# Blocks of branch B behind the first head of their tile, and an order of steps from durations of a trace, in an eight-core encoder block

## The chip, the cores and the metric

The kernel runs on all 8 cores of one Trainium2 chip. Each core computes one of the 8 sequences of the batch with its own copy of the weights, and no core waits for another. The metric is the device time in microseconds of the slowest core.

## The reference, cut to what matters

Per sequence of 4096 tokens of width 1024, with 16 meta tokens in front, one layer of

```
z      = rms_norm(h)                      # h = x with the meta tokens in front
y_a    = differential_attention(z)        # branch A: 4 heads of 2 x 64, all keys, ALiBi, two softmaxes, rms_norm
y_b    = windowed_gqa(z)                  # branch B: 8 heads, 2 kv heads, keys within 128 positions, sinks
merged = sigmoid(z @ Wga) * (y_a @ w_ba) + sigmoid(z @ Wgb) * (y_b @ w_bb)
h      = h + merged @ w_o
h      = h + (silu(n @ w_gate) * (n @ w_up)) @ w_down     # n = rms_norm(h), d_ff = 2816
out    = rms_norm(h)[16:]
```

## The kernel before, in words

The work has a first stage (norm of the input, projections to K, V, Q, all written to scratch in device memory; about the first 300 us) and a second one that is one long list of steps, `steps`, which a planner in the host program (`Order.build`) writes out. All five engine programs walk the same list, each takes from it what is its own, and semaphores tie them together. So the planner alone decides in which order TensorE, ScalarE (ACT), VectorE (DVE), GpSimd (POOL) and the DMA queues see their work.

The sequence is cut into 8 tiles T = 0 to 7 of 512 queries (the title's "tiles two to seven" are T = 1 to 6). For each tile `attention_tables` lists *visits* (scores, steps "s") and *pvs* (products with V, steps "v"):

- Branch A, the heads in the order HEADS = (3, 2, 1, 0). Head 3 and head 2 see nearly all 32 key blocks, head 1 up to 20, head 0 up to 8; keys beyond fall under the threshold THR. Each head has two passes (s = 0, 1). A visit computes up to four score tiles 128x512 in PSUM banks 0 to 3 (line 1074), ACT takes the exponential of each into one of 8 buffers Pt (line 1303; line 1306 for the diagonal blocks, after a DVE bias, line 1435), and four matmuls of 129 columns each multiply it with V (line 1113).
- Branch B: for the four query blocks i of the tile, 6 units each (two kv heads times three neighbour blocks). The bias goes in as a matmul with the identity (line 1084), the scores on top (line 1089), the exponential is line 1306, and the products with V are line 1126. DVE normalizes each half block (lines 1474 to 1481) into `ybb`. In this kernel the blocks of B stand at the end of each tile, behind head 0.
- After each head a chain "fin" 0 to 6 runs through DVE and POOL (reciprocals, two scalings, a sum, squares, a root, a last scaling into `ybf4`), then TensorE transposes the result ("yt", line 1150). A block of B is transposed by "bt" (line 1158). These transposes go in the order in which they were made, and the last product of block i of B waits for "bt" of block i - 2, as the two `ybb` buffers ask.
- The meta keys have a job per tile and branch: "mA" (line 1134) needs the queries of all four heads of the tile, "mB" (line 1142) those of branch B; ACT then writes PmA or PmB.

The rest of TensorE's work is *fill*: first the gates "G" (line 1167) of all tiles, which ACT writes out through four buffers `gst` to scratch; then for tile T - 1, while tile T is in attention: "Y" (line 1179: branch outputs times weights, 16 jobs, each closed by DVE line 1523 and each pair by a POOL addition, line 1710), "W" (line 1195, 8 jobs), the square of ACT, the root of POOL and the DVE scaling that make `hsb` (line 1537), "tr" (line 1205, transposes of a block, closed by DVE line 1543), "gu" (line 1216) and "dn" (line 1231). "Y" must wait for the last "bt" of its tile and for the last "dn" of the tile before; the first "W" for all POOL additions; the first "gu" for the last "tr". Fill jobs use banks 6 and 7 in turn, and "yt", "bt", "mA", "mB" go only between two jobs.

The planner keeps a clock for each engine and a table of when each result is ready, worked out from durations written into `emit`, `other` and `flush`. At each point it lists what could go next (a visit, a product, a transpose, a meta job, a fill step), takes those ready within 0.05 us of the earliest, and of these the first by kind, fill last. Only where fill is late against attention, `part[f] < share[a] - LEAD`, fill goes first; share and part run from T to T + 1 over a tile's attention and over its fill, so LEAD = 0.08 says that fill lags attention by 8% of a tile.

POOL's queue holds, in the same order, the loads of K at the end of each pass (for three passes on), of the next tile's queries of a head at the end of its second pass (lines 1614 to 1616), of V after the last product of a head (two heads on), and of branch B's queries (line 1619) when the tile ends. SP's queue loads weights, gates and x and stores gates and output.

The last 120 us or so are the fill of the last tile alone.

## Time and profile before

| | |
|---|---|
| median of 3 runs | 2497.41 us (2489.04 to 2554.64) |
| the profiled execution | 2500.12 us; span of its slowest core, core 0, 2498.6 us |
| spans of the 8 cores | 2478.0 to 2498.6 us |
| TensorE busy | 2388.4 us, 96% of the span |
| ACT, DVE, POOL busy | 1286.3, 1091.9, 497.2 us |

The profile is of one execution and of its slowest core. Busy TensorE time counts a matmul from its start to a modelled end, so short gaps between matmuls are inside it. Times in views are microseconds from the start of the span. "PEclk" is TensorE's granted clock: 1.00 is 2.4 GHz and 0.50 is 1.2 GHz.

### The profile page before, as it was taken

How to read it: one execution, taken by the hardware profiler on the slowest of the kernel's cores; microseconds unless marked ns; L12 is line 12 of the kernel's file. 1: busy time of each engine (PE TensorE's matmuls, PEld its weight loads, DVE VectorE, ACT ScalarE, POOL GpSimd, SP SyncE). 2: the span in 40 equal slices, each digit the busy share in tenths (PEclk: the TensorE clock that was granted, in tenths of full speed). 3: DMA queues.
4: the chain of work that ended last, by engine and by line, in shares of the span. 5: the costliest groups of instructions: out<-in, count | busy, mean ns of one | idle time of the engine just before them, and what ended most of it. 6: DMA issues, size and time to landing. Idle time of an engine off the chain costs nothing.

```text
span 2498.6 us, 55024 instructions; the slowest of 8 cores (2478.0 to 2498.6 us)
## 1 busy us (share of the span) xinstructions
PE 2388.4 (96%) x17232; PEld 1209.7 (48%) x17232; DVE 1091.9 (44%) x2218; ACT 1286.3 (51%) x2233; POOL 497.2 (20%) x710
## 2 busy tenths in 40 slices
PE   5999998899999999999999999999999999999898
PEld 3555444444455454554555455445544554554443
DVE  3444111013445564455445545554545455545532
ACT  2323264555565566655665565556555655664111
POOL 2112101022221321122112212220222122211200
PEclk9999999999999999999999999999999999999999
DMA  9889478965587463346435533553364336433452
GB/s 196 159 185 177 107 207 168 199 177 186 191 169 161 164 237 111 118 167 212 127 109 187 204 112 124 197 184 120 117 212 161 115 127 236 145 112 125 153 188 102
DMA packets 153374, 402.52 MB, mean 161 GB/s; under 512 B 16288, under 2 KB 58528, under 8 KB 151056
## 3 DMA queue, kind: packets, MB, share of 16 engines
q1 hardware_dynamic: 107136, 308.49, 37.7%
q0 software_dynamic: 45968, 90.51, 17.9%
q8 instruction: 160, 2.62, 0.4%
q14 instruction: 110, 0.90, 0.1%
HBM read 362.20 MB, written 88.64 MB: 180 GB/s over the span
## 4 chain that ended last, share of the span: by engine, by line
PE 87%; DMA 7%; DVE 2%; issue 2%; ACT 2%; POOL 0%; SPq 0%; DVEq 0%; ACTq 0%; POOLq 0%
PE psf L1216 25%; PE psf L1113 13%; PE psf L1231 12%; PE psf L1074 7%; PE psf L1167 7%; PE psf L1195 5%; PE psf L1179 4%; DMA g_scr<-gst 3%; PE psf L1034 2%; PE psf L1019 2%; PE psf L1007 2%; PE psf L1031 2%; PE psf L1084 2%; DMA Wqb<-w_qb 1%; PE psf L1126 1%
## 5 line engine op out<-in xcount | busy, mean ns | idle before, releaser
L1303 ACT ACTIVATE Pt<-psf,cst 128x512 bf16<-128x512 f32 x1160 | 722.3, 688 | 266.7 <-PE psf L1074 174.8
L1216 PE MATMUL psf<-mT,Wr 128*128 128x512 bf16 x2816 | 664.5, 381 | 6.8 <-DVE tg L1549 2.8
L1216 PEld LDWEIGHTS psf<-mT,Wr 128*128 128x128 bf16 x2816 | 254.8, 98 | 341.2 <-issue 84.6
L1113 PE MATMUL psf<-kvv,Pt 128*128 128x129 bf16 x5664 | 405.5, 221 | 10.5 <-ACT Pt L1303 5.0
L1113 PEld LDWEIGHTS psf<-kvv,Pt 128*128 128x128 bf16 x5664 | 354.4, 98 | 119.0 <-issue 43.8
L1306 ACT ACTIVATE Pt<-psf 128x512 bf16<-128x512 f32 x444 | 245.5, 599 | 256.4 <-DVE psf L1435 122.5
L1231 PE MATMUL psf<-Wr,hidT 128*128 128x512 bf16 x1408 | 332.9, 380 | 3.7 <-DVE yT L1515 1.9
L1435 DVE SCALAR_TENSOR_TENSOR psf<-wtab,psf 128x512 f32<-128x512 f32 x256 | 165.8, 689 | 221.5 <-PE psf L1074 221.4
L1167 PE MATMUL psf<-Zt,Wg 128*128 128x512 bf16 x1024 | 241.7, 385 | 11.5 <-ACT gst L1321 10.5
L1074 PE MATMUL psf<-qs,kvk 64*128 64x512 bf16 x708 | 218.4, 385 | 10.3 <-ACT Pt L1303 8.6
L1074 PE MATMUL psf<-qn,kvk 64*128 64x512 bf16 x708 | 218.7, 386 | 6.6 <-DMA kvk<-k_scr 4.4
L1339 ACT ACTIVATE tg<-psf 128x512 f32<-128x512 f32 x176 | 105.1, 597 | 206.7 <-PE psf L1216 205.8
L1549 DVE SCALAR_TENSOR_TENSOR tg<-tg,psf 128x512 f32<-128x512 f32 x176 | 120.4, 684 | 208.0 <-ACT tg L1339 207.6
L1231 PEld LDWEIGHTS psf<-Wr,hidT 128*128 128x128 bf16 x1408 | 126.1, 98 | 164.1 <-issue 38.2
L1553 DVE TENSOR_TENSOR hidT<-tg,psf 128x512 bf16<-128x512 f32 x176 | 121.0, 687 | 119.9 <-PE psf L1216 114.7
L1167 PEld LDWEIGHTS psf<-Zt,Wg 128*128 128x128 bf16 x1024 | 95.4, 99 | 134.1 <-issue 37.6
L1625 POOL DMA_DIRECT2D kvk<-k_scr x64 | 38.6, 604 | 594.5 <-PE psf L1074 589.3
L1570 POOL TENSOR_SCALAR stt<-stt 128x1 f32<-128x1 f32 (+1 forms) x97 | 22.7, 234 | 631.1 <-ACT junk L1347 295.8
L1321 ACT ACTIVATE gst<-psf 128x512 f32<-128x512 f32 x128 | 76.4, 597 | 128.0 <-PE psf L1167 84.5
L1179 PE MATMUL psf<-yT,Wr 128*128 128x512 bf16 x512 | 124.2, 379 | 5.5 <-DVE sgG L1523 3.8
L1523 DVE SCALAR_TENSOR_TENSOR sgG<-sgG,psf 128x512 f32<-128x512 f32 x128 | 87.5, 687 | 67.8 <-PE psf L1179 61.0
L1467 DVE SCALAR_TENSOR_TENSOR acc<-psf,cst,acc 128x129 f32<-128x129 f32 x224 | 63.1, 344 | 117.1 <-PE psf L1113 116.9
(127 smaller groups left out, 2265.6 us busy)
## 6 DMA issues: line engine op xcount, KB each, us to landing
Wr<-w_scr SPq DMA_DIRECT2D x316, 512.0 KB, 4.7
g_scr<-gst SPq DMA_DIRECT2D x128, 256.0 KB, 5.3
sgG<-g_scr SPq DMA_DIRECT2D x64, 512.0 KB, 10.2
w_scr<-w_units POOLq DMA_DIRECT2D x40, 512.0 KB, 16.9
kvv<-v_scr POOLq DMA_DIRECT2D x16, 1032.0 KB, 7.6
xt<-x SPq DMA_DIRECT2D x32, 512.0 KB, 8.8
kvk<-k_scr POOLq DMA_DIRECT2D x32, 512.0 KB, 6.1
h<-x SPq DMA_DIRECT2D x32, 512.0 KB, 7.1
```

The source lines that it names most:

```text
L1074: ins = pe.matmul(bank(u["bank"]), lhsT=KV_K[kp % 3][c * 64:(c + 1) * 64, at:at + 128], rhs=q[c * 64:(c + 1) * 64, h, :], start=True, stop ...
L1113: ins = pe.matmul(PS3[:, 4 + qb // 2, at:at + 129], lhsT=pt[:, qb * 128:(qb + 1) * 128], rhs=va, start=(x["first"] and qb in (0, 2)), stop ...
L1167: ins = pe.matmul(bank(rbank(name)), lhsT=Wg[:, c, br * 1024 + f * 128:br * 1024 + (f + 1) * 128], rhs=Zt[t][:, c, :], start=(c == 0), sto ...
L1179: ins = pe.matmul(bank(rbank(st)), lhsT=w[:, c * 512 + (f % 4) * 128:c * 512 + (f % 4 + 1) * 128], rhs=yT[:, br * 4 + c, :], start=(c == 0 ...
L1195: ins = pe.matmul(bank(rbank(name)), lhsT=mT[:, 4 * part + c, blk * 128:(blk + 1) * 128], rhs=w[:, c * 512:(c + 1) * 512], start=(part == ...
L1216: ins = pe.matmul(bank(rbank(name)), lhsT=w[:, c * 256 + f % 2 * 128:c * 256 + (f % 2 + 1) * 128], rhs=mT[:, c, :], start=(c == 0), stop=( ...
L1231: ins = pe.matmul(bank(rbank(name)), lhsT=hidT[:, f, blk * 128:(blk + 1) * 128], rhs=w[:, c * 512:(c + 1) * 512], start=(f == 0), stop=(f ...
L1303: act.activation(out=Pt[u["e"] % 8][:, :], in_=bank(u["bank"]), func=AF.Exp, scale=0.125, bias=cst[:, col:col + 1]).then_inc(a_p, 1)
L1306: act.activation(out=Pt[u["e"] % 8][:, :], in_=bank(u["bank"]), func=AF.Exp, scale=0.125).then_inc(a_p, 1)
L1435: ve.scalar_tensor_tensor(out=bank(u["bank"]), in0=wtab[:, off:off + 512], scalar=-8.0 * SLOPE_A[u["h"]], in1=bank(u["bank"]), op0=ALU.mul ...
L1549: ve.scalar_tensor_tensor(out=tg[f % 2][:, :], in0=tg[f % 2][:, :], scalar=1.0, in1=bank(rbank(gate)), op0=ALU.add, op1=ALU.mult).then_inc ...
L1553: ve.tensor_tensor(out=hidT[:, f, :], in0=tg[f % 2][:, :], in1=bank(rbank(up)), op=ALU.mult).then_inc(v_free, 1)
```

## The change

1. `BLOCKS_AT` says for each tile behind how many heads its blocks of B stand: behind the first (head 3) in tiles T = 1 to 6, still at the end in T = 0 and 7. The heads and the blocks become two inner functions, and what hung on "tile_end" for branch B's queries hangs on "blocks_end".
2. `LEADS` gives each tile its own lag of the fill: 0.14, 0.14, 0.10, 0.12, 0.12, 0.12, 0.06, 0.08 in place of 0.08.
3. The durations and latencies of the planner are others, most of them shorter by 0.03 to 0.3 us with a longer landing; the queries of each head are told ready 8 us after their pass (before: all of them 10 us after head 0's last pass), those of branch B 12 us after the blocks (before 25).
4. "Y" may start only after "yt" of the tile's head 0 (which the order of the transposes gave before). "mA" is listed at the end of head 0's last pass, "mB" at the end of the blocks.

No instruction is added or taken away; the steps are the same ones in another order.

```diff
-LEAD = 0.08
+LEADS = (0.14, 0.14, 0.1, 0.12, 0.12, 0.12, 0.06, 0.08)
 HEADS = (3, 2, 1, 0)
+BLOCKS_AT = (4, 1, 1, 1, 1, 1, 1, 4)
...
+    for T in range(8):
+        for hi in range(5):
+            if hi == BLOCKS_AT[T]:
+                blocks_of(T)
+            if hi < 4:
+                head_of(T, hi, HEADS[hi])
         visits[-1]["tile_end"] = True
...
-                    rd["b", u["e"]] = self.run("dve", [("s", u["pair"])], 0.65) + 0.15
+                    rd["b", u["e"]] = self.run("dve", [("s", u["pair"])], 0.6) + 0.18
...
-                        rd["p", u["e"]] = self.run("act", [need] + ([slot] if slot else []), 0.63 if wide else 0.56) + LAND
+                        rd["p", u["e"]] = self.run("act", [need] + ([slot] if slot else []), 0.57 if wide else 0.48) + 0.26
...
-        return {"yt": 0.33, "bt": 0.33, "tr": 0.6}.get(k, 0.867)
+        return {"yt": 0.225, "bt": 0.225, "tr": 0.45}.get(k, 0.864)
...
-            if "pass_end" in v and v["pass_end"][1:] == (0, 1) and v["T"] < 7:
-                rd["q", v["T"] + 1] = rd["qm", v["T"] + 1] = t + 10.0
-            if "tile_end" in v and v["T"] < 7:
-                rd["qb", v["T"] + 1] = t + 25.0
-                self.metas += [("mA", v["T"] + 1), ("mB", v["T"] + 1)]
+            if "pass_end" in v and v["pass_end"][2] == 1 and v["T"] < 7:
+                rd["q", v["T"] + 1, v["pass_end"][1]] = rd["qm", v["T"] + 1] = t + 8.0
+                if v["pass_end"][1] == HEADS[-1]:
+                    self.metas.append(("mA", v["T"] + 1))
+            if "blocks_end" in v and v["T"] < 7:
+                rd["qb", v["T"] + 1] = t + 12.0
+                self.metas.append(("mB", v["T"] + 1))
...
-                    rd["m"] = self.bank[b]
-                    rd["m", T] = rd["m"] = self.run("pool", ["m"], 1.3) + 0.1
+                    rd["m"] = self.bank[b] - 0.11
+                    rd["m", T] = rd["m"] = self.run("pool", ["m"], 1.22) + 0.3
...
-                self.bank[b] = rd["mT", st[1]] = self.run("dve", ["job"], 1.2) + LAND
+                self.bank[b] = rd["mT", st[1]] = self.run("dve", ["job"], 1.13) + 0.34
...
-            rd["sqa"] = self.run("act", [("W", T, blk)], 1.25) + 0.1
-            rd["rs", T, blk] = self.run("pool", ["sqa"], 1.0) + 0.1
+            rd["sqa"] = self.run("act", [("W", T, blk)], 1.15) + 0.17
+            rd["rs", T, blk] = self.run("pool", ["sqa"], 0.94) + 0.17
...
-            return ("bt", st[1], 4 * st[1] + 3) in done and (st[1] in (0, 7) or ("dn", st[1] - 1, 1, 3, 5) in done)
+            return ("bt", st[1], 4 * st[1] + 3) in done and ("yt", st[1], HEADS[-1]) in done and (st[1] in (0, 7) or ("dn", st[1] - 1, 1, 3, 5) in done)
...
-                late = a < len(visits) and f < len(fill) and part[f] < share[a] - LEAD
+                late = a < len(visits) and f < len(fill) and part[f] < share[a] - LEADS[visits[a]["T"]]
...
-            elif k == "s" and "tile_end" in st[1] and st[1]["T"] < 7:
+            elif k == "s" and "blocks_end" in st[1] and st[1]["T"] < 7:
                 T = st[1]["T"]
                 po.wait_ge(t_s, tile_pairs[T])
                 load_qb(T + 1)
```

## Rows read from the trace of the kernel before

**Rows 1.** The page: the span, and the busy time of each engine.

```profile
span 2498.6 us, 55024 instructions; the slowest of 8 cores (2478.0 to 2498.6 us)
PE 2388.4 (96%) x17232; PEld 1209.7 (48%) x17232; DVE 1091.9 (44%) x2218; ACT 1286.3 (51%) x2233; POOL 497.2 (20%) x710
```

**Rows 2.** Windows of TensorE: stretch, length, busy (matmuls), clock, DMA share, GB/s.

```profile
300.00:641.00 341.00, 315.52 (x2126) 0.97 0.74 183
641.00:2278.00 1637.00, 1596.56 (x12360) 0.99 0.49 157
```

**Rows 3.** Windows of TensorE, from a tile's first Y to its first gu, seven tiles.

```profile
1373.00:1424.00 51.00, 46.46 (x343) 0.98 0.68 238
...
sum 377.00, PE 350.19; mean PE 50.03
```

**Rows 4.** Windows of TensorE, from the first block of B to the next Y, six tiles.

```profile
sum 271.00, PE 263.71; mean PE 43.95
```

**Rows 5.** Windows of TensorE, the five stretches at low clock between 641 and 2278.

```profile
sum 24.00, PE 22.03; mean PE 4.41
```

**Rows 6.** Waits of TensorE from 641 to 2278: in total, times, longest us.

```profile
PE psf L1205 <- DVE hsb L1537: 6.6, 5, 2.1
PE psf L1113 <- ACT Pt L1303: 5.0, 8, 1.4
PE psf L1195 <- POOL mT L1710: 4.2, 3, 2.5
...
PE psf L1158 <- ACT PmA L1312: 1.8, 5, 0.4
```

**Rows 7.** Timeline of TensorE: start, us, instructions; last dn, first Y, a wait at tr.

```profile
1366.06 2.33 PE L1231 MATMUL psf<-Wr,hidT 128*128 128x512 bf16 x10
...
1373.38 1.89 PE L1179 MATMUL psf<-yT,Wr 128*128 128x512 bf16 x8
...
1418.48 0.61 PE L1205 MATMUL psf<-ident,hsb 128*128 128x128 bf16 x8 [2.14 <-DVE hsb L1537]
```

**Rows 8.** Timeline of TensorE: a visit of B, and two of its products.

```profile
1334.47 1.03 PE L1084 MATMUL psf<-bwt,ident 128*128 128x512 bf16 x4
...
1335.97 1.04 PE L1231 MATMUL psf<-Wr,hidT 128*128 128x512 bf16 x4
1336.84 0.41 PE L1126 MATMUL psf<-VmB,PmB 128*128 128x65 bf16 x8
1337.08 0.66 PE L1126 MATMUL psf<-Vb,Pt 128*128 128x65 bf16 x16
```

**Rows 9.** Timeline of TensorE: a visit of A, and three of its products.

```profile
1426.33 0.39 PE L1074 MATMUL psf<-qs,kvk 64*128 64x512 bf16 x1
...
1426.86 0.86 PE L1113 MATMUL psf<-kvv,Pt 128*128 128x129 bf16 x12
1427.56 1.03 PE L1216 MATMUL psf<-mT,Wr 128*128 128x512 bf16 x4
```

**Rows 10.** The page's groups: busy, mean ns of one, idle before and its releaser.

```profile
L1303 ACT ACTIVATE Pt<-psf,cst 128x512 bf16<-128x512 f32 x1160 | 722.3, 688 | 266.7 <-PE psf L1074 174.8
...
L1306 ACT ACTIVATE Pt<-psf 128x512 bf16<-128x512 f32 x444 | 245.5, 599 | 256.4 <-DVE psf L1435 122.5
```

**Rows 11.** Timeline of POOL: loads behind head 0's last pass, and the fin chain.

```profile
1323.40 0.64 POOL L1625 DMA_DIRECT2D kvk<-k_scr  x1 [2.99 <-PE psf L1074]
...
1325.09 0.54 POOL L1616 DMA_DIRECT2D qs<-qa_scr  x1
...
1337.52 1.04 POOL L1573 TENSOR_TENSOR ss<-ss,mhalf 128x4 f32<-128x4 f32 x1
```

**Rows 12.** Timeline of DVE: where the same fin chain begins.

```profile
1331.89 0.18 DVE L1492 RECIPROCAL rr<-acc 128x4 f32<-128x4 f32 x1
```

**Rows 13.** Line 1616, a load of one head's queries (64 KB).

```profile
DMA to landing us min/median/max: 2.2/5.3/16.2
```

**Rows 14.** Timeline of ACT: an exponential behind the wait at tr.

```profile
1419.03 0.60 ACT L1306 ACTIVATE Pt<-psf 128x512 bf16<-128x512 f32 x1 [1.38 <-DVE psf L1435]
```

More of the change, by code:

```diff
@@ L421, in emit @@
             rd["bank"] = self.bank[b] if first else 0.0
-            rd["job"] = self.run("pe", ["bank"] + self.needs(st), cost) + LEAVE
+            rd["job"] = self.run("pe", ["bank"] + self.needs(st), cost) + (0.315 if k in ("G", "mA", "mB") or k == "gu" and st[3] == 0 else
+                                                                           0.27 if k in ("yt", "bt", "tr") else 0.335)
             if not last:
@@ L440, in emit @@
                 T, blk, half = st[1:4]
[L441 removed]
+                self.bank[b] = rd["W", T, blk] = self.run("dve", ["job"], 0.6) + 0.34
                 if half == 1:
@@ L903, in build_nc @@
     pass_pairs = {v["pass_end"]: v["units"][-1]["pair"] for v in visits if "pass_end" in v}
-    tile_pairs = [v["units"][-1]["pair"] for v in visits if "tile_end" in v]
+    tile_pairs = [v["units"][-1]["pair"] for v in visits if "blocks_end" in v]
     head_pv = {(x["T"], x["h"]): x["v"] for x in pvs if x["br"] == "A"}
```

115 lines of the change are left out of this document (59 added, 56 removed).

## The prediction

> **What bounds the kernel now.** I read the page first: the span is 2498.6 us and TensorE is busy in 2388.4 of it, 96%, with ACT at 51% and DVE at 44% [rows 1]. The change neither adds nor takes away an instruction, so what TensorE computes stays, and the only time that another order can give back is TensorE's idle time, the time at its low clock, and short gaps inside the busy time. So the second view is TensorE's windows by stage. From 641 to 2278 us, the seven tiles in which a tile's attention runs beside the fill of the tile before, the window is 1637.0 long and 1596.6 busy: 40.4 us idle. From 300 to 641, attention of tile 0 beside the gates, 341.0 less 315.5, 25.5 idle [rows 2]. Third, the 1637 us are cut by phase of a tile. The seven stretches from the first Y to the first gu are 377.0 long and 350.2 busy: 26.8 idle, nearly two thirds of it [rows 3]. The six from the first block of B to the next Y have 271.0 less 263.7, 7.3 idle [rows 4]. What is left, the long gu and dn stretches, has 40.4 less 26.8 less 7.3, 6.3 idle. Fourth, the granted clock: five stretches of 24.0 us in all, 22.0 of them busy, ran at 0.50, which is 1.2 GHz; the same matmuls at 2.4 GHz would have taken half, so they cost 11.0 us [rows 5]. Each follows a piece in which TensorE had waited.
>
> The ceiling for the reordered tiles is therefore 40.4 and 11.0, 51.4 us, 2.1% of the time. Two per cent, 50 us, is about what a measurement of this kernel can tell from no change, so "faster by over 2%" would need nearly every wait to go.
>
> Who ends the waits: `hsb` for the transposes tr 6.6 us, exponentials for products of A 5.0, POOL's additions ahead of the first W 4.2, the transposes bt behind a meta job 1.8 [rows 6].
>
> **The blocks of B, moved behind head 3.** Two things follow.
>
> First, what stands beside tr. The chain W, DVE, ACT's square, POOL's root, DVE's `hsb`, tr has no fill behind it, and TensorE lives on attention alone. A visit of A takes TensorE 0.53 us for four units (1426.33 to 1426.86), 0.13 each, and three units' products 0.70, 0.23 each [rows 9]: 0.37 us for each 0.688 us exponential [rows 10], so A alone fills 53% of TensorE. B's visit takes 1.50 us for four units (1334.47 to 1335.97), 0.38 each, and the products of two units 0.24, 0.12 each [rows 8]: 0.50 us for each 0.599 us exponential, 83%. B also needs no bias from DVE, and here the bias of a diagonal block was late for ACT by 1.38 us just behind the 2.14 us wait at tr [rows 7, 14]. Where B covers the chain, the idle share falls from 47% to 17%, a cut of 64%.
>
> Does B cover it? By the planner's weights head 3 has 2 x (28 x 1.7 + 4 x 2.0), 111 of a tile's 353, so B would run from share 0.31 to 0.40. A tile's fill has 172 steps (16 Y, 16 W, 4 tr, 88 gu, 48 dn) and the last tr is the 36th, 0.21. With a lag of 0.12 it comes at 0.33, with 0.14 at 0.35, with 0.10 at 0.31, with 0.06 at 0.27. In the trace the last wait at tr stands at 1418.5 in a tile that began at 1354, 0.26 of its 245 us and not 0.29, so the overlap is at B's first part only, in four of the seven tiles (T = 1, 3, 4, 5), and in two (T = 2, 6) nearly none. The four have some 3.6 us each of idle time at tr and the exponentials behind it (the front from 1373 has 51.0 less 46.5, 4.5, of which about 0.9 is at Y [rows 3]): 14.4 us. Full cover would save 64%, 9.2; none saves 0. I take three quarters, 7, because the longer lag also moves the diagonal group of head 3's first pass away from tr.
>
> Second, what stands at the end of a tile. Before, the last bt waits behind "yt" of heads 1 and 0, whose transposes go only between jobs of fill, and Y waits for it: dn ended at about 1368.3 and Y began at 1373.4 [rows 7], 5 us in which TensorE had attention alone. After, B has long been transposed, and Y follows dn at once. That is worth part of the 7.3 us [rows 4] and the 1.8 of bt behind the meta job [rows 6]: between 0 and 7.3, I take 3.
>
> **The clock.** Three of the five low stretches follow the waits at tr; two follow the first W's wait for POOL, which the change doesn't touch. Three cost 11.0 x 3/5, 6.6 us. If the waits shrink by half or more I expect most of these stretches to go: 0 to 6.6, I take 4.
>
> **What is added.** Before, B stood between head 0 and the next tile's head 3, some 20 us of attention, over the loads of head 0's next queries and the meta job that needs them. Now nothing does. The queue is POOL's: behind head 0's last pass go a load of K and three of queries, the last issued at 1325.09 and done issuing 0.54 later, 2.2 us after the first [rows 11]; it lands 5.3 us later at the median, 2.2 to 16.2 [rows 13]. So the queries are there at 1330.9, 8.4 us after a pass whose K load waited until 1323.4 for it (the visit ended at about 1322.5). The planner is told 8.0. mA stands in TensorE's queue, and visits, products and fill behind it wait too: 0.4 us at the median landing in each of five tiles, 2 us; 0 where the job falls late; at the longest landing seen, 10.9 more, 55 if every tile had it, which I count only in the range. I take 2. In one sentence apart, the Trainium skill's page "DMA: Bandwidth & Descriptors", section "Anatomy of one DMA", gives a DMA issued from GpSimd about 2.0 us and its bytes over 436 GB/s, 2.2 us for these 64 KB: by it the queries would be there 3 us before the planner's 8.0 and this term would be 0; the 5.3 us row is from this queue under its real load, and it decides.
>
> V of head 3, loaded after head 1, loses the same 20 us of slack; head 0 still lies between, about 20 us. Cost 0; if that cover were gone it would be a few us a tile.
>
> **LEADS and the durations.** Total fill is unchanged, and at the end of attention what has not been done is done alone, at a TensorE that is then full. The last tile keeps its 0.08 and its blocks at the end, so the tail (from 2278) I cost at 0, with 3 us either way for a different remainder. In tile 0 a lag of 0.14 puts gates later beside the exponentials; its 25.5 us idle [rows 2] are mostly ACT held by the stores of the gates, which no duration in the planner describes. From -6 to +6, I take 0.
>
> **The sum.** 7 + 3 + 4 - 2 = 12 us less. Against the profiled execution's own 2500.1 us (span 2498.6 and 1.5 around it) that is 2488; the median of the runs shown, 2497.4, lies 2.7 lower, and I predict a median of 2485. The forecast's own range is 2475 to 2493.
>
> **Rivals.**
>
> *The waits go nearly whole.* If the planner, with durations of the trace, finds an order in which tr, W and the clock all recover, 26.8 falls to some 10, 7.3 to 4, and the clock gives 9: 29 us, 2468. For it: every lag was chosen tile by tile. Against it: the wait of W for POOL's additions (4.2) is a chain that no neighbour shortens.
>
> *The waits only move.* Attention gets ahead during the chain in either order, and the planner already knew tr's price; B's stretch takes over what head 3 lost. Then within 5 us of before, 2497. For it: idle in the gu and dn stretches is 6.3 us over 989, so only the front matters, and there the overlap with B is small.
>
> *Slower: head 3's fin chain holds B.* The third block of B may end only after bt of the first, and this stands behind "yt" of head 3. The fin chain from the reciprocal to the root took from 1331.89 to 1338.56, 6.7 us [rows 11, 12], plus a DVE scaling of 1.1, a transpose and a copy, about 9; POOL's four loads behind head 3's last pass (2.2) and the roots of W (about 0.9 each, two of them) stand in the same queue now, 13 in all. B's third block ends at the earliest after 18 exponentials of 0.599, 10.8 us [rows 10]. If fill is held by tr then, TensorE waits the 2 us difference, with W's own root behind POOL's chain as much again, and the clock falls each time: 4 and 2 us, six tiles, 36, less the 12 gained: 24 slower, 2521. It decides from the point where B's third block ends less than 13 us behind head 3. Against it: gu steps stretch B to 20 us wherever fill is free, and the old place had two fin chains ahead of B.
>
> **Chances.** The forecast 0.50; the waits go whole 0.10; they only move 0.27; the fin chain holds B 0.13. The time most likely is 2485. Low end: the second case's middle lies at 2468 and its lower half is left out, with the noise of a median 2460. High end: the third case whole, and the weak half of the fourth, 2510. Faster by over 2% needs 2447 or less, which only all of the ceiling gives: 0.03. Slower by over 2% needs 2547, the fourth case with long landings at mA on top: 0.04. Within 2%: 0.93.
>
> **What would show it.** Right: the idle time of the fronts from 26.8 to about 18; `hsb`'s 6.6 us to 3 or less; one to three low stretches in place of five; Y starting right behind dn; mA waiting for nothing or under 1 us; the last 120 us as before. Wrong: a wait of products of B or of bt for DVE, over 2 us a tile (the fourth case); new low stretches around B; a wait of the meta job or of a first product for a DMA; or a gain in the gates' stretch that outweighs all of these, which would make the time right for a reason that I don't give.

## The result, and the profile after

The changed kernel takes 2507.08 us (median of 19 runs, 2501.06 to 2515.54), the kernel before 2500.54 us beside it on the same chips (19 runs). The ratio is 1.0034, with a 95% interval of 1.0023 to 1.0045: slower by some 8 us, a small loss (well under 2%) but clear of the noise. In some executions the cores of one die or of both ran for a time at a lower granted clock than the others; the ratios leave these executions out, the medians hold them. The forecast was 2485 us, 12 us less than before. 2507 lies inside the range of 2460 to 2510, but on the other side of the kernel before.

The page's span and busy times, as in [rows 1]; the slowest core is now core 1:

```profile
span 2501.5 us, 55024 instructions; the slowest of 8 cores (2472.4 to 2501.5 us)
PE 2386.1 (95%) x17232; PEld 1220.2 (49%) x17232; DVE 1094.3 (44%) x2218; ACT 1285.4 (51%) x2233; POOL 502.1 (20%) x710
```

The instruction counts are those of before. The windows by stage answer to [rows 2]. The first now ends at 648, where the last gate ends on this core, and the second is the seven tiles again:

```profile
300.00:648.00 348.00, 320.95 (x2175) 0.97 0.74 179
648.00:2281.00 1633.00, 1587.03 (x12301) 0.99 0.50 158
```

The first stretch is 7.0 us longer, the second 4.0 shorter. Two cores are compared here, and the order also moves matmuls over the border (2175 in place of 2126). So for all that follows I use one measure: from the start of one matmul to the start of the next, less what its columns take at 2.4 GHz, summed over a stretch (a short step between two parallel 64-row matmuls counts as one). It holds TensorE's waits, the low clock and the small gaps between matmuls, and leaves out the work. It is averaged over the six cores of an execution whose records are complete (in each profile two of the eight, 2 and 4 or 0 and 6, lack some 300 matmuls). "Gates" is from the first score of tile 0 to the first Y; "tiles" from there to the first Y of the last tile, seven stretches; the tail after it is 13.9 us in nearly every run.

| us over the columns | gates | tiles | in all |
|---|---|---|---|
| before | 41.0 | 188.2 | 243.0 |
| changed | 50.1 | 182.2 | 246.2 |

So the tiles gained 6.0 us, and the gates' stretch, which I had costed at nothing, lost 9.1. These 3.2 us are a mean over the cores of one execution; the ratio, 8.5 us, is of the slowest core over many. The spans of all cores in the executions behind the ratios join the two. The mean core went from 2487.0 us (104 executions of the kernel before, in this comparison's experiments) to 2490.1 (19 executions), 3.1 more, as the columns say. The slowest core went from 2499.8 to 2505.5, 5.7 more: the cores of one execution lie further apart in the changed kernel. The remaining 3 us aren't placed.

The cores also say how fine the measure is. Gates lies between 33 and 48 us on single cores before and between 45 and 58 after, so a mean of six is uncertain by some 2 us, and a difference of under 4 between two kernels is not told apart by it. Tiles is uncertain by 1 to 4 us.

**In the tiles.** The waits of TensorE on core 1 from 648 to 2281 answer to [rows 6]:

```profile
PE psf L1197 <- DVE sgG L1541: 10.8, 6, 4.3
PE psf L1213 <- POOL mT L1728: 7.2, 4, 3.1
PE psf L1131 <- DVE acc L1483: 5.1, 2, 4.9
PE psf L1131 <- ACT Pt L1321: 4.0, 9, 0.8
```

Lines above 900 are 18 higher than before: 1197 is Y, 1213 is W, 1131 the products of A. The 6.6 us of tr for `hsb` are gone. The view of the tile `hsb` has only one short wait at that line, for another reason:

```profile
L1223 PE MATMUL psf<-ident,hsb x256: 216/219/230, 688.0 to 2369.1; 128*128 128x128 bf16 x128
its engine sat idle before it (us, times) until:
  DVE h L1575: 0.6, 1
```

In their place stand waits that the forecast didn't price. Y waits for DVE, and DVE for a load of gates. TensorE's timeline, and DVE's at the same time:

```profile
1858.04 1.89 PE L1197 MATMUL psf<-yT,Wr 128*128 128x512 bf16 x8 [0.51 <-DVE yT L1529]
...
1869.29 2.29 PE L1197 MATMUL psf<-yT,Wr 128*128 128x512 bf16 x5 [4.27 <-DVE sgG L1541]
```

```profile
1868.35 1.28 DVE L1541 SCALAR_TENSOR_TENSOR sgG<-sgG,psf 128x512 f32<-128x512 f32 x2 [5.26 <-DMA sgG<-g_scr]
```

Five loads of 512 KB are issued only once the last dn has freed their buffers, and Y begins meanwhile, with two that were loaded earlier. Here, 10 us after Y's first job, DVE still stands on one of the five. Y starts 2.0 to 4.8 us behind the start of dn's last matmul, before 3.0 to 5.4 on core 0, so about a us sooner on average. It doesn't follow dn at once because it now has to wait for the transpose of head 0, the condition that the change itself puts in; here that comes 3.4 us behind dn, and Y is no sooner than before:

```profile
1856.91 0.38 PE L1168 MATMUL psf<-ident,ybf 128*128 128x128 bf16 x4 [1.03 <-DVE ybf L1521]
```

At this place the loads are also late. The DMA issues of this tile change, 1845 to 1872:

```profile
sgG<-g_scr SPq DMA_DIRECT2D x6, 512.0 KB, 16.7
kvv<-v_scr POOLq DMA_DIRECT2D x1, 1032.0 KB, 12.8
```

With B behind head 3 the last product of a head, and with it the load of V for two heads on (1032 KB), has slid to this place: it is issued at 1847.96, some 5.6 us before the last dn ends, and is under way until 1861. In the kernel before no V load stands within 14 us ahead of a last dn. At this change of tile stand 2.6 of the 7.5 us that Y waits for gate loads in all the tiles, on the mean of six cores. The change of tile after it has a V load 9 us ahead and nearly no wait (0.1), and the four before it have none within 11 us and 4.8 us of waits (1.1 in the kernel before); what makes these isn't found.

The longest wait of TensorE in the tiles hides a gate load too. The load of the last gates lands late, DVE stands on it, and a product of branch A waits for DVE's sum behind it:

```profile
2129.40 0.69 DVE L1541 SCALAR_TENSOR_TENSOR sgG<-sgG,psf 128x512 f32<-128x512 f32 x1 [5.23 <-DMA sgG<-g_scr]
2130.75 0.27 PE L1131 MATMUL psf<-VmA,PmA 128*128 128x129 bf16 x2 [4.89 <-DVE acc L1483]
```

On the mean of six cores DVE stood 3.9 us for gate loads in the tiles before, and 26.1 after. And W waits for POOL's last addition, which in turn stands behind a fin step of another head in POOL's queue:

```profile
1640.66 1.26 POOL L1728 TENSOR_TENSOR mT<-sgG 128x512 bf16<-128x512 f32 x1 [4.44 <-DVE rr L1507]
```

```profile
1642.26 2.33 PE L1213 MATMUL psf<-Wr,mT 128*128 128x512 bf16 x7 [3.11 <-POOL mT L1728]
```

POOL's own wait is for `rr`, which is not an input of the addition: in the timeline POOL takes its instructions in order, and the fin step's wait came first. Over six cores, Y's waits for `sgG` in the tiles went from 1.4 to 7.5 us, W's for POOL from 4.5 to 7.8, and tr's from 6.4 to nothing.

The seven windows from a tile's first Y to its first gu [rows 3] show where in the sequence this falls (three of them and the sum):

```profile
648.10:702.70 54.60, 52.98 (x442) 1.00 0.69 242
...
1858.00:1915.70 57.70, 50.00 (x372) 0.94 0.66 235
2105.10:2163.50 58.40, 51.02 (x400) 0.97 0.68 230
sum 396.60, PE 364.74; mean PE 52.11
```

The first is 1.6 us idle, the two late ones 7.7 and 7.4, with a low clock in both. The sum is 31.9 us idle, where before it was 26.8; the expected 18 did not come.

**In the gates' stretch.** TensorE's longest waits from 300 to 648:

```profile
PE psf L1092 <- ACT Pt L1324: 9.0, 2, 8.6
PE psf L1185 <- ACT gst L1339: 8.7, 8, 3.2
PE psf L1102 <- ACT Pt L1324: 3.0, 1, 3.0
```

ACT's timeline shows what the 8.6 us are. The exponentials that the scores wait for are queued behind a gate, and the gate waits for a store that is to free its buffer:

```profile
437.90 0.60 ACT L1339 ACTIVATE gst<-psf 128x512 f32<-128x512 f32 x1 [1.13 <-PE psf L1185]
449.33 0.60 ACT L1339 ACTIVATE gst<-psf 128x512 f32<-128x512 f32 x1 [10.84 <-DMA g_scr<-gst]
449.83 1.57 ACT L1324 ACTIVATE Pt<-psf 128x512 bf16<-128x512 f32 x3
```

```profile
450.56 0.58 PE L1092 MATMUL psf<-qs,kvk 64*128 64x512 bf16 x1 [8.62 <-ACT Pt L1324]
```

Its 0.58 us where 0.39 is usual [rows 9] is the low clock: the granted clock was 0.50 from 445.0 to 455.2, from within the wait on. Beside it, POOL had stood 10.81 us at a fin step and then issued four weight conversions (transfers of 512 KB to scratch) in one go. The DMA issues of 425 to 452 and their median time to landing:

```profile
443.69 2.88 POOL L1616 DMA_DIRECT2D w_scr<-w_units  x4
```

```profile
w_scr<-w_units POOLq DMA_DIRECT2D x6, 512.0 KB, 21.6
g_scr<-gst SPq DMA_DIRECT2D x8, 256.0 KB, 14.0
```

The gates' stores took 14.0 us there, against 5.1 at the median of the run. The Trainium skill's page "DMA: Bandwidth & Descriptors", section "Issuing engines are not separate DMA queues", says that transfers started by SP and by GpSimd run on the same 16 DMA engines and interleave. The trace agrees as far as it goes: SP's stores take 14.0 us while POOL's transfers are under way.

### The profile page after: what moved, and what is told of

The parts are those of the page before. It is cut to its first block, busy times and chain, and to the rows that moved or that the text cites. A ratio compares the mean times of both kernels' runs of the same rounds, so it can differ in the third digit from the quotient of the medians.

```text
span 2501.5 us, 55024 instructions; the slowest of 8 cores (2472.4 to 2501.5 us)
## 1 busy us (share of the span) xinstructions
PE 2386.1 (95%) x17232; PEld 1220.2 (49%) x17232; DVE 1094.3 (44%) x2218; ACT 1285.4 (51%) x2233; POOL 502.1 (20%) x710
## 4 chain that ended last, share of the span: by engine, by line
PE 81%; DMA 12%; DVE 2%; issue 2%; ACT 1%; POOL 1%; SPq 0%; DVEq 0%; ACTq 0%; POOLq 0%
PE psf L1234 25%; PE psf L1131 12%; PE psf L1249 11%; PE psf L1092 7%; PE psf L1185 6%; PE psf L1213 5%; DMA sgG<-g_scr 4%; DMA g_scr<-gst 3%; PE psf L1052 2%; PE psf L1049 2%; PE psf L1037 2%; PE psf L1025 2%; PE psf L1197 2%; PE psf L1102 2%; DMA Wqb<-w_qb 1%
## 5 line engine op out<-in xcount | busy, mean ns | idle before, releaser
L1197 PE MATMUL psf<-yT,Wr 128*128 128x512 bf16 x512 | 126.8, 387 | 16.1 <-DVE sgG L1541 13.1
L1541 DVE SCALAR_TENSOR_TENSOR sgG<-sgG,psf 128x512 f32<-128x512 f32 x128 | 86.8, 687 | 105.8 <-PE psf L1197 67.9
L1728 POOL TENSOR_TENSOR mT<-sgG 128x512 bf16<-128x512 f32 x64 | 84.8, 1324 | 179.3 <-DVE sgG L1541 170.7
```

Of the source, the lines that this page charges most:

```text
L1197: ins = pe.matmul(bank(rbank(st)), lhsT=w[:, c * 512 + (f % 4) * 128:c * 512 + (f % 4 + 1) * 128], rhs=yT[:, br * 4 + c, :], start=(c == 0 ...
```

## The experiments

Each kernel ran five rounds beside the kernel before. Ratios are to the kernel before; "gates" and "tiles" are the measure above. Edits are against the changed kernel unless said. Every one of them, also those called a part "alone", keeps two smaller parts of the change: the new ready times of the queries (8 and 12 us) and the new conditions of "Y", "mA" and "mB". No run tells what these are worth; only the kernel before, and it with a fifth buffer, are without them. Where "the mean core" stands, it is the mean span of the 8 cores over the executions behind the ratio, against the kernel before beside it, good to some 2 us; for the changed kernel it is +3.1.

### Which part does it

```diff
-LEADS = (0.14, 0.14, 0.1, 0.12, 0.12, 0.12, 0.06, 0.08)
+LEADS = (0.08, 0.14, 0.1, 0.12, 0.12, 0.12, 0.06, 0.08)
```

> The changed kernel with the lag of tile 0 back at 0.08, all else as changed. In the profiles the mean stretch from the first score to the first Y is 320.6 us before and 334.0 after, with 41.0 and 50.1 us of it over the matmuls' columns at 2.4 GHz. Theory L, the longer lag in tile 0 costs this: the stretch is back at some 321 us and its overhead at 41, and the ratio to the kernel before is 0.9995 (the 11 us that tiles 1 to 5 won, less the 5 that tiles 6 and 7 lost). Theory D, the new durations pack the gates closer than their stores empty the four buffers: the overhead stays at 50 and the ratio at 1.003.

Measured: 2497.43 us, ratio 0.9989 (0.9963 to 1.0015); gates 41.7, tiles 176.0. As the theory of the lag has it: with one number put back, the gates' stretch is about where it was before, and the loss is gone. The mean core is at -7.9, 11 us under the changed kernel.

In the next one all durations and latencies are the old ones (but for the ready times of the queries); the lags and the place of B are as changed.

```diff
-0.57 if wide else 0.48) + 0.26
+0.63 if wide else 0.56) + LAND
...
```

> Blocks of B behind head 3 and the new lags, but every duration and landing of the planner as before (the ready times of queries stay changed). Theory D: the stretch to the first Y falls back to an overhead of 41 us, against 50.1 in the changed kernel. Theory L: it stays at 50. For tiles 1 to 5, whose overhead fell from 137.2 to 126.0 us: if B's place and the lags did it, it stays at 126; if the durations did, it goes back to 137.

Measured: 2498.65 us, 0.9985 (0.9960 to 1.0010); gates 41.5, tiles 175.6. Here the lag of tile 0 is still 0.14, and yet the stretch is as short as before, as the theory of the durations has it. Either part put back takes the loss away; how these two go together is taken up below, with more executions. (This one was the fastest of twelve, its mean core 6 us under their average; over all twelve the mean core is at -4.9, 8 us under the changed kernel.) Tiles one to five, asked at 126 or 137, came to 120.

B at the end of every tile, durations and lags as changed:

```diff
-BLOCKS_AT = (4, 1, 1, 1, 1, 1, 1, 4)
+BLOCKS_AT = (4, 4, 4, 4, 4, 4, 4, 4)
```

> New durations and new lags, but the blocks of B at the end of every tile, as before. Theory P, that B's place made the gain in tiles 1 to 5 (overhead 137.2 to 126.0 us): it is back near 137, the ratio to the kernel before near 1.008. Theory R, that the lags or the durations made it: it stays near 126, the ratio 1.003. If B's place costs the 5 us that tiles 6 and 7 lost (Y5 to Y7, 51.0 to 56.2), these are gone here.

Measured: 2491.30 us, 0.9960 (0.9944 to 0.9977); gates 51.1, tiles 172.3. So the second theory held for the tiles (126 us in tiles one to five), and the total fell below both: without the part that gives the change its name the kernel is faster than with it, by some 18 us by the ratios (the slowest core) and by some 10 on the mean core. The first tile pays for it (31.4 over the columns against 22.9), the sixth, seventh and eighth gain (67.9 against 83.8).

The place of B alone, with old durations and every lag 0.08:

```diff
-LEADS = (0.14, 0.14, 0.1, 0.12, 0.12, 0.12, 0.06, 0.08)
+LEADS = (0.08, 0.08, 0.08, 0.08, 0.08, 0.08, 0.08, 0.08)
...
```

> Blocks of B behind head 3, with the old durations and a lag of 0.08 in every tile. Both theories on the gates expect an overhead of 41 us up to the first Y. Theory P: tiles 1 to 5 have 126 us of overhead, and with the loss at tiles 6 and 7 the ratio is 0.998. Theory R: tiles 1 to 5 stay at 137, ratio 1.000 to 1.002.

Measured: 2531.61 us, 1.0113 (1.0080 to 1.0147); gates 41.0, tiles 213.0. Neither theory had this: tiles one to five came to 154 us where 126 or 137 was asked, and the kernel is slower than any other with four buffers. The waits at tr (line 1221 here) are all still there. That by itself is what the forecast's shares say of a lag of 0.08, where the last tr comes at 0.29 and B begins at 0.31:

```profile
PE psf L1195 <- DVE sgG L1539: 9.6, 7, 3.4
PE psf L1211 <- POOL mT L1726: 7.6, 4, 3.4
PE psf L1129 <- ACT Pt L1319: 6.7, 10, 1.4
PE psf L1221 <- DVE hsb L1553: 5.9, 5, 2.1
```

The two other parts alone. Durations, with every lag 0.08 and B at the end:

> One part of the change alone: the new durations and latencies, with every lag at 0.08 and the blocks of B at the end of every tile. Theory (the harm in the gates' stretch needs the new durations and the longer lag of tile 0 together; in the tiles after it durations and lags help each other): what TensorE needs over its columns stays near before's 41 us in the gates' stretch (up to 45), and comes from 188 to some 180 in tiles one to seven; ratio to the kernel before 0.997. Rival (the new durations alone bring the harm of the gates' stretch): 50 us there, ratio 1.000 or over.

Measured: 2513.72 us, 1.0040 (1.0019 to 1.0061); gates 39.2, tiles 199.7. Neither theory holds as a whole. The gates' stretch isn't harmed, as the first had it; the ratio is over 1.000, as the rival had it, but for another reason: the tiles get worse by 11 us instead of better. Durations closer to the trace gave a worse order by themselves.

Lags, with the old durations and B at the end:

> One part alone: the eight lags, with the durations of the kernel before and the blocks of B at the end of every tile. Theory (as for the run with the durations alone): the gates' stretch stays at 41 to 45 us over its columns; the waits for hsb at tr go from 6.4 us to under 2, since these follow the lag; tiles one to seven come from 188 to some 178; ratio 0.996. Rival (the lag of tile 0 alone brings the harm): 50 us in the gates' stretch, ratio 1.000 or over.

Measured: 2496.15 us, 0.9972 (0.9950 to 0.9994); gates 48.0, tiles 180.8. The tiles do as the theory said, the gates' stretch as the rival. By this one execution "both together" was wrong; the section on the gates' stretch has more of them.

TensorE's waits for `hsb` on core 1 are 2.6 us with the lags alone, 3.0 with the durations alone, and 1.0 with both and B at the end (6.6 before on core 0 [rows 6]). Lags and durations remove most of them. The place of B takes the last us: 1.0 to nothing with the new durations, and 2.6 to 1.3 with the old ones (six cores).

### The waits in the tiles

B behind the first head only in T = 1, lag 0.08 in tile 0:

```diff
-LEADS = (0.14, 0.14, ...
-BLOCKS_AT = (4, 1, 1, 1, 1, 1, 1, 4)
+LEADS = (0.08, 0.14, ...
+BLOCKS_AT = (4, 1, 4, 4, 4, 4, 4, 4)
```

> The changed kernel with the lag of tile 0 at 0.08 and the blocks of B behind head 3 in tile 1 alone, at the end in all others. If the overheads of the stages add up as the profiles so far have them (first score to first Y 41.7 us as in the kernel with the old lag of tile 0, tile 1 22.9 as in the changed kernel, the later ones 141.0 as with all blocks at the end, the tail 13.9), the sum is 219.5 us against 243.0 before and the ratio 0.991. If B's place helped tile 1 only by what it handed to the next tiles, the sum is 228 and the ratio 0.994, as with all blocks at the end.

Measured: 2479.38 us, 0.9911 (0.9879 to 0.9943); gates 45.5, tiles 161.4. Core 1 from first to last Y has none of the two new waits among its largest; these are the first three:

```profile
PE psf L1131 <- ACT Pt L1321: 3.5, 7, 0.8
PE psf L1092 <- ACT Pt L1321: 2.5, 4, 0.8
PE psf L1176 <- DVE h L1575: 2.5, 3, 0.8
```

The sum came out as the first theory had it (220.8 against 219.5 over the columns), with 4 us more in the gates' stretch and 2.5 less in the tiles. The same with B at the end of every tile:

> New durations and new lags but 0.08 in tile 0, and the blocks of B at the end of every tile. Sum of the overheads by stage: 41.7 up to the first Y and the rest as with all blocks at the end, 186.3: 228 us against 243.0 before, ratio 0.994. Against the kernel with the mix, it says what B behind head 3 is worth in tile 1: 8.5 us if it is worth there what the stages say, 0 if it only moved a wait.

Measured: 2486.96 us, 0.9939 (0.9911 to 0.9966); gates 44.7, tiles 169.3, as the stages had it (227.9). The intervals of these two ratios overlap; the mean core tells them apart, -22.3 and -12.2. And that one with B behind the first head in two late tiles:

```diff
-BLOCKS_AT = (4, 4, 4, 4, 4, 4, 4, 4)
+BLOCKS_AT = (4, 4, 4, 4, 4, 1, 1, 4)
```

> The version with lag 0.08 in tile 0 and B at the end of every tile (0.994), but with B behind the first head in tiles T = 5 and 6. Theory (B behind the first head costs TensorE time in the late tiles, in the waits of Y for gate loads and of W for POOL's additions): the two stretches of these tiles from the first Y to the next first Y need 4 us each more over their columns, 8 in all; ratio 0.997. Rival (the place of B costs nothing there, and what the changed kernel loses in these tiles comes from what went before them): under 2 us, ratio 0.994.

Measured: 2498.22 us, 0.9975 (0.9955 to 0.9994); gates 45.1. The stretches of T = 5, 6 and 7 need 0.6, 4.9 and 2.7 us more than with B at the end, 8.2 in all. On the mean of six cores the 4.9 are Y's waits for gate loads (2.4), W's for POOL (1.9) and the transpose of head 0 (0.6), and of the 2.7, 1.7 are the wait for DVE's sum behind a late gate load. Core 1 has them from 1846 to 2301:

```profile
PE psf L1197 <- DVE sgG L1541: 3.1, 2, 2.2
PE psf L1131 <- DVE acc L1483: 2.3, 2, 2.1
PE psf L1131 <- ACT Pt L1321: 2.0, 3, 0.8
PE psf L1213 <- POOL mT L1728: 1.9, 1, 1.9
```

The place of B costs in the late tiles and pays in the first; that is shown. The split differs from what I had written (4 each in T = 5 and 6): each effect falls one tile later, at the change from T to T + 1. The V load is back in the same place too, issued 5.6 us before the last dn ends, and the gate loads take 13.6 us at the median:

```profile
sgG<-g_scr SPq DMA_DIRECT2D x6, 512.0 KB, 13.6
```

With B behind the first head in T = 1 alone they take 10.4 there and no V load stands beside them; with B at the end of every tile, the kernel that differs from this one by the place of B in T = 5 and 6 alone, 12.7:

```profile
sgG<-g_scr SPq DMA_DIRECT2D x6, 512.0 KB, 10.4
```

```profile
sgG<-g_scr SPq DMA_DIRECT2D x6, 512.0 KB, 12.7
```

One core of one execution scatters by as much as this, so the mean of six cores decides. At this change of tile the five loads take 14.1 us at the median with the V load and 11.1 without, the first lands 12.9 us behind dn against 9.3, and Y waits 2.5 us against 0.1. All nine kernels with a V load at this place have medians of 13.1 to 14.6, the one with it 4 us earlier 11.5, and the ten without it 9.7 to 11.6. That it is the V load, and not something else that moves with B, is still an inference; a run that moves it alone was not made.

Is it then enough to tell the planner when the gate loads land? It believed 6 to 18 us after the last dn; on core 1 they land 10.4 to 21.7 us after it in T = 1 to 6, counted from the start of its last matmul.

```diff
-rd["sg", T + 1, f] = rd["job"] + 3.0 + 3.0 * (f - 1)
+rd["sg", T + 1, f] = rd["job"] + 9.3 + 2.0 * (f - 1)
...
-rd["sg", T, 7] = rd["m"] + 8.0
+rd["sg", T, 7] = rd["m"] + 14.0
```

> The changed kernel, but the planner is told when the loads of a tile's gates land by the trace: 11.3 us behind the last dn for the first of five and 2 us more for each (told before: 6 and 3 more), 14 us for the seventh (told: 8). Theory S, that Y now stands so close behind dn that it waits for these loads: TensorE's waits at Y for DVE's sgG, 7.5 us in tiles 1 to 7 in the changed kernel against 1.5 before, fall under 3, the overhead of the tiles from 182.2 to some 174, and the ratio to the kernel before from 1.003 to 1.000. Rival: the time only moves to other waits (attention alone is then held by ACT), the overhead stays at 182 and the ratio at 1.003.

Measured: 2501.99 us, 1.0012 (0.9992 to 1.0031); gates 50.2, tiles 179.3. Y's waits went, 7.5 to 0.4 us in the tiles, but the tiles gained only 2.9: the time turned up in other waits, first of all of products of A for exponentials (on core 1 from 4.0 to 9.9 us). The interval holds the expected 1.000 and the rival's 1.003 alike.

### What holds the gates' stretch

Up to the first Y, TensorE has the same work in the same order in several of these kernels, since the blocks of B in T = 1 and all that follows come later (in the changed kernel they begin at 694 us, the first Y at 648). So their executions can be taken together. With four buffers and the old conversions, on the mean of six cores each:

| lags | durations | executions | gates, us | ACT's wait for the stores, us |
|---|---|---|---|---|
| 0.08 (the kernel before) | old | 1 | 41.0 | 37.4 |
| 0.08 | new | 1 | 39.2 | 33.6 |
| as changed | old | 2 | 44.8 (41.5 and 48.0) | 41.4 |
| as changed, tile 0 at 0.08 | new | 4 | 44.3 (41.7 to 45.5) | 35.0 |
| as changed | new | 3 | 50.5 (50.1 to 51.1) | 46.9 |

The two executions of one order in the third line differ by 6.5 us, which says how little one of them proves. Taken together, the loss of 9.5 us is largest where lags and durations are both new; the durations alone bring none; the lags alone bring some 4, with an uncertainty of nearly 3. Of the loss, 6.2 us go with the lag of tile 0; the 5 between the fourth line and the second go with the lags of the later tiles, of which that of T = 1 falls into the end of this stretch. The column of ACT shows the same: what the stores hold back is longest where both are new.

The conversions of POOL, one at every third step of the gates in place of one at every second:

```diff
-if st[2] % 2 == 1 and st[1] > 0 and 7 + st[1] * 4 + st[2] // 2 < 30:
-    cast_unit(7 + st[1] * 4 + st[2] // 2)
+q = (st[1] - 1) * 8 + st[2]
+if q >= 0 and q % 3 == 0:
+    cast_unit(11 + q // 3)
```

> The changed kernel with the 19 casts of weights (512 KB each on POOL's queue) that stand among the gates one every third step f from tile 1 of the gates on, not one every second. Theory C, that in the changed order casts bunch up behind a waiting instruction of POOL and hold the stores of the gates, and these hold ACT: the overhead up to the first Y falls from 50.1 us towards 45, the longest wait of ACT for a store from 8 us to 5. Rival: the casts have no part in it, the stretch stays at 334 us and 50 of overhead.

Measured: 2498.53 us, 0.9992 (0.9971 to 1.0014); gates 46.6, tiles 172.5. The gates' stretch gave back 3.5 us, which the scatter of the cores doesn't tell from nothing; the mean core is at -5.4, 8.5 us under the changed kernel, so that the edit is worth more than its own stretch shows. In the version above (0.9911) the same edit was tried again:

> The version with lag 0.08 in tile 0 and B behind the first head in T = 1 alone (0.991), and POOL's and ACT's conversions of weights in the gates' stretch at one per three jobs from the start in place of one per two. Theory (bunched conversions hold ACT and POOL there): the gates' stretch comes from 45.5 us over its columns to some 42, ratio 0.989 to 0.990. Rival (the stores of the gates set this stretch, not the conversions): 45 us and 0.991.

Measured: 2473.42 us, 0.9887 (0.9843 to 0.9932); gates 39.4, tiles 162.1. 6.1 us less there, and the mean core at -28.3 against -22.3. The version above has one place where POOL issues four conversions within 12 us, this one none.

The stores, by a fifth buffer for the gates (it lies on the bytes of `junk`, which this stretch doesn't use):

```diff
-gst = [G.alloc("gst", [128, 512], F32) for _ in range(4)]
+gst = [G.alloc("gst", [128, 512], F32) for _ in range(4)] + [nc.alloc_sbuf_tensor_at("gst_j", [128, 512], F32, offset=junk_at)]
...
-act.wait_ge(d_gst[g % 4], 16 * (g // 4))
+act.wait_ge(d_gst[g % 5], 16 * (g // 5))
```

> The changed kernel with a fifth buffer for the gates on their way to scratch (it takes the bytes of junk, which is unused in that stretch). Theory (in the gates' stretch ACT stands on the stores with exponentials behind it, and the new order makes that longer): ACT's waits on these stores in the stretch come from 45 us to some 35, what TensorE needs over its columns there from 50 to some 45, ratio to the kernel before 1.001. Rival (other waits set this stretch: POOL's and ACT's conversions, the order itself): the stores' wait falls, but TensorE's 50 us stay within 2, ratio 1.003.

Measured: 2487.52 us, 0.9956 (0.9919 to 0.9992); gates 37.2, tiles 181.0. One more buffer is worth 13 us there, much more than the 5 that I expected. With three in place of four:

> The changed kernel with three buffers for the gates in place of four, the doubled cost to the run with five. Theory (the stores hold ACT, and ACT holds TensorE): ACT's waits on the stores rise from 45 us to 60 or more and TensorE's time over its columns in the gates' stretch from 50 to 57 or more; ratio 1.006 or over. Rival (the stores don't reach TensorE): 50 to 52 us there, ratio 1.003.

Measured: 2529.88 us, 1.0132 (1.0087 to 1.0177); gates 73.8, tiles 178.5. The windows of core 1 with five and with three buffers, each to the end of its last gate:

```profile
300.00:630.00 330.00, 317.37 (x2183) 0.98 0.77 189
```

```profile
300.00:665.00 365.00, 328.02 (x2191) 0.96 0.67 172
```

12.6 us idle against 37.0, and DMA moves 189 GB/s against 172, where the changed kernel moved 261 from 1372 to 1428 us. So it isn't the mean rate of the transfers that holds this stretch: the time of a single store to its landing is what a small ring of buffers turns into a stall. But it had still to be asked whether this is why the *change* lost:

> The kernel before with the fifth buffer for the gates, its order and durations untouched. Theory (what the change loses in the gates' stretch it loses by ACT's waits on the stores, and with five buffers both orders get rid of them): the gates' stretch comes from 41 us over TensorE's columns to some 37, as the changed kernel's did, and the rest stays at 202; ratio to the kernel before 0.9985. Then with five buffers the change as a whole is faster, by 2 to 3 in a thousand (0.9956 against 0.9985). Rival (the order of the kernel before gains as much from a buffer as the changed one did, 13 us): 0.995 or less, and the change still loses or comes out even.

Measured: 2482.92 us, 0.9944 (0.9923 to 0.9966); gates 27.6, tiles 185.9. My theory fell. The kernel before gains 13.4 us by the buffer, as much as the changed one (12.9), and the changed one stays 9.6 us behind it in this stretch. The stores are a cost of both orders. Which part brings the 9.6, with the buffer:

> Five gate buffers, the lags and the place of B as changed, all durations as before. With five buffers the kernel before needs 27.6 us over TensorE's columns in the gates' stretch and the changed one 37.2. Theory (the new durations bring this difference): 28 to 30 us here, and some 177 in the tiles after it; ratio to the kernel before 0.992. Rival (the lag of tile 0 brings it): 37 us, ratio 0.996.

Measured: 2487.64 us, 0.9934 (0.9920 to 0.9948); gates 36.6, tiles 178.6.

> Five gate buffers and the new durations alone, every lag 0.08 and B at the end of every tile. Theory (the new durations bring the difference in the gates' stretch): 36 to 38 us there; with 199 us in the tiles after it, as with the durations alone and four buffers, ratio 1.002. Rival (the lag of tile 0 brings it): 28 us and 0.998.

Measured: 2500.45 us, 0.9984 (0.9970 to 0.9999); gates 29.0, tiles 200.2. In the gates' stretch the rival holds in both: with the longer lags 36.6 and 37.2, without them 27.6 and 29.0, whatever the durations, a clearer answer than with four buffers: there the durations add to the lags, here they don't. ACT's waits on the stores go the same way: 31.6 and 36.1 us with the lags, 20.1 and 23.3 without. The place of B goes with the lags in these four kernels, but comes behind this stretch.

The fifth buffer in the fastest version:

> The best version so far (lag 0.08 in tile 0, B behind the first head in T = 1 alone, conversions one per three jobs; 0.989) with the fifth buffer. Theory: the gates' stretch comes from 39.4 us over its columns to some 36, ratio 0.987. Rival (the stores don't reach TensorE): 39 us and 0.989.

Measured: 2464.77 us, 0.9879 (0.9836 to 0.9921); gates 38.1, tiles 168.5. It is the fastest median, 1.2% under the kernel before, though the intervals of 0.9879 and 0.9887 overlap nearly whole. The 38.1 must not be read as it stands. In the profiled execution, the slowest of the six with 2485.48 us, cores 2 and 3 ran from 561 to 723 us at a granted clock of 0.81, and the other six at 0.99 or 1.00; the window of core 3 and the same of core 5:

```profile
561.00:722.80 161.80, 159.42 (x1093) 0.81 0.58 159
```

```profile
561.00:722.80 161.80, 157.08 (x1290) 1.00 0.74 184
```

The four complete cores without it (1, 4, 5 and 7) have 32.6 us in the gates' stretch and 163.6 in the tiles. So the fifth buffer shortened the stretch here too, by some 7 us against 39.4, more than the expected 3; the mean core is at -32.4 against -28.3.

## Why the prediction was wrong, by its own steps

**The step that failed is "In tile 0 a lag of 0.14 puts gates later beside the exponentials ... I take 0."** The term measured +9.1 us, outside the -6 to +6 that I gave it. Put back alone it takes 8.4 us away in one execution and 6.2 on the mean of those with the same order. The lags of all tiles make 9.0 and 8.2 us with five buffers, whatever the durations; with four they make some 4 with the old durations and 11 with the new. So the step is the lags beside a ring of four stores, and how much of it needs the new durations too stays open. I had read rightly that ACT is held by the stores there, and then took it for a thing that the order leaves as it is; its waits went from 37.4 to 45.4 us. Why the longer lag makes it worse is also only partly found. In every kernel with the long lag in tile 0 and the old conversions there are two places where POOL issues four conversions within 12 us, in every one with the short lag one (the kernel with both the long lag and old durations has two as well), and one such place stands beside the 10.84 us wait above. Spreading them gave 3.5 us, within the scatter. The other 5 or so are open.

**B covers tr (7 us): wrong.** tr's waits went altogether, more than I forecast, but mostly by the lags and durations: with both of these and B at the end 1.0 us is left, and the place of B is worth that last us. The lag, which I had named as a side effect, is a larger part than the cover; so are the durations, which I had not priced. The 64% was also sized with how long an exponential lasts (0.688 and 0.599 us), and not with how fast ACT starts one after another; three in 1.57 us above are one every 0.49. By that, B's 0.50 us for each would have covered the chain whole, and the size is wrong as well as the place. The place of B costs or gains by which tile it is in: with changed lags and durations 8.5 us gained in T = 1 and some 16 lost in T = 5 to 7.

**Y at once behind dn (3 us): wrong.** The last bt went out of the way, and the transpose of head 0 took its place: the change puts it in as a condition of Y, and I had left it out. Y starts only about 1 us sooner, and meets the gate loads: 1.4 to 7.5 us. This was the question to ask of a stall that goes: what is late next. The loads (issued after the last dn) stood in the trace of before, and I didn't look at them. I had named the V load only for the head that needs it (0 us, and that held: no wait for it in the tiles), not for what it stands beside. With POOL's additions behind a fin step (4.5 to 7.8) the two took 9.4 us, where I had expected a gain of 3. The rival of head 3's fin chain was near in kind, POOL's in-order queue, but it named products of B and bt as the victims, and those wait 1.7 us and less.

**The clock (4 us): right in direction, too high.** Half of the busy time at the clock of 0.50, which is what it costs, was 9.1 us in the tiles before and 6.5 after, on the mean of six cores: 2.6 gained. In the gates' stretch it took 2.2 of that back (5.4 to 7.6).

**The wait of mA (-2 us): too high.** One wait of 0.9 us for a query load on core 0, none on core 1. The loads landed 5.0 us after issue at the median, as before (5.3). The Trainium skill's fit in "DMA: Bandwidth & Descriptors", "Anatomy of one DMA", gives an estimate of 2.2 for these 64 KB; the measured 5.0 decides.

**The tail (0 us): right.** 13.9 us over its columns before and after.

In sum: tiles -6.0 where I had -12, gates +9.1 where I had 0. That 2507 still lies inside the stated range is luck of a wide range: the direction was wrong, and the tiles gained by other steps than those I had summed. The case "the waits only move" came nearest, and even it had no term for the gates.

## What to carry to other kernels

- When a step is to start earlier because its old blocker goes, list everything else that it consumes and when that lands. Here it was a burst of loads that only the last step of the old tile lets go, with another large load slid onto it.
- A lag that helps in one stage is not free in another: a stage with its own bottleneck (here ACT on a ring of four store buffers) has its own best value. Test the parts of a reordering one at a time, and in pairs: the named part of this one loses, another gains, and the parts don't add (the durations alone cost 11 us in the tiles, beside the lags they gain 8).
- An engine that takes its instructions in order and stores results can stand on the slowest landing of a store and not on the median one, and what is ready behind it waits too. Here the fifth buffer (2 KB in each of the 128 partitions) was worth 13 us in either order, more than the change under study lost.
- Before a stage is read from one profiled execution, look at how far its cores lie apart and whether each had its clock.

## What was not expected of the hardware

- A store of 256 KB lands in 5.1 us at the median and took 14.0 while 512 KB transfers of another engine were under way; three, four and five buffers gave 73.8, 50.1 and 37.2 us over the columns, though DMA moved under 200 GB/s on the mean of this stretch in all of them (core 1).
- Five 512 KB loads issued within 4 us land 9 to 18 us after their issue; at one and the same change of tile they took 11.1 us at the median without and 14.1 with a 1032 KB load under way, on the mean of six cores.
- Two cores of one die ran for 161.6 us at a granted clock of 0.81 while the other six of the chip had 0.99 or 1.00 in the same time.
- Of the planner, not of the chip: durations read from a trace made the order worse (188.2 to 199.7 us in the tiles) until the lags were changed with them (172.3).
